# Sums of squares of the RMS norms in pairs: VectorE adds two fp32 squares, TensorE sums four tiles instead of eight

**Profile.** How to read it: one execution, slowest core, us unless ns; L and a number is a source line. 1 busy time by engine, 2 the same in 40 slices (tenths; PEclk the granted TensorE clock), 3 DMA queues, 4 the chain that set the end, 5 groups by cost and what they waited for, 6 DMA issues and landing times.

```text
span 2430.6 us, 41118 instructions; the slowest of 8 cores (2421.6 to 2430.6 us)
## 1 busy us (share of the span) xinstructions
PE 2343.7 (96%) x13522; PEld 1270.1 (52%) x13522; DVE 1250.8 (51%) x1956; ACT 882.8 (36%) x1613; POOL 745.3 (31%) x977
## 2 busy tenths in 40 slices
PE   5789999999999998999999999999999999999998
PEld 3334444456665444455565544445666644446665
DVE  3665555347745673354453554354674476443324
ACT  3654525333223231344244343453332323232223
POOL 3233223233433331233233322322333243222321
PEclk8899999999999998999999999999999999999999
DMA  9355677685565553665777677677655555455551
GB/s 205 72 75 73 85 99 93 88 121 74 68 76 69 74 70 43 78 88 78 96 96 93 82 93 88 88 94 109 78 70 70 70 70 70 63 79 92 88 100 71
DMA packets 196590, 205.96 MB, mean 85 GB/s; under 512 B 7624, under 2 KB 186992, under 8 KB 196356
## 3 DMA queue, kind: packets, MB, share of 16 engines
q0 software_dynamic: 181056, 179.58, 58.0%
q1 hardware_dynamic: 15044, 23.68, 3.3%
q10 hardware_dynamic: 288, 0.09, 0.0%
HBM read 373.97 MB, written 10.89 MB: 158 GB/s over the span
## 4 chain that ended last, share of the span: by engine, by line
PE 90%; issue 3%; DVE 3%; DMA 2%; ACT 2%; POOL 1%; ACTq 0%; DVEq 0%; SPq 0%; POOLq 0%
PE ps L783 71%; PE ps L698 4%; PE ps L561 2%; PE ps L621 2%; PE ps L598 2%; PE ps L646 2%; PE ps L679 2%; PE ps L721 1%; DVE TR L1511 1%; DMA TR<-x_s 1%; PE ps L815 1%; PE ps L663 0%; DMA ring<-w_in 0%; PE ps L532 0%; PE ps L629 0%
## 5 line engine op out<-in xcount | busy, mean ns | idle before, releaser
L783 PE MATMUL ps<-HT,ring 128*128 128x512 bf16 (+3 forms) x5120 | 932.8, 341 | 1.7 <-DVE X L1584 1.0
L783 PE MATMUL ps<-XN,ring 128*128 128x512 bf16 (+2 forms) x5088 | 925.4, 338 | 0.6 <-ACT RT L1116 0.6
L783 PEld LDWEIGHTS ps<-HT,ring 128*128 128x128 bf16 x5120 | 495.9, 98 | 404.0 <-issue 17.2
L783 PEld LDWEIGHTS ps<-XN,ring 128*128 128x128 bf16 x5088 | 496.1, 98 | 398.4 <-issue 4.6
L1818 POOL TENSOR_TENSOR HT<-RT 128x512 bf16<-128x512 f32 (+2 forms) x480 | 455.4, 953 | 392.4 <-ACT RT L1116 385.0
L1116 ACT ACTIVATE RT<-ps 128x347 f32<-128x347 f32 (+2 forms) x640 | 324.9, 512 | 646.3 <-PE ps L783 605.5
L1584 DVE TENSOR_TENSOR X<-X,ps 128x512 f32<-128x512 f32 (+3 forms) x640 | 367.8, 581 | 269.0 <-PE ps L783 263.3
L1709 POOL DMA_DIRECT2D ring<-ffn_w x128 | 116.4, 909 | 653.1 <-PE ps L783 521.3
L1591 DVE TENSOR_TENSOR HT<-RT 128x512 bf16<-128x512 f32 (+2 forms) x160 | 103.0, 644 | 413.1 <-ACT RT L1116 412.6
L907 ACT ACTIVATE SQ<-X 128x512 bf16<-128x512 f32 x240 | 142.7, 622 | 98.7 <-PE ps L561 84.5
L1511 DVE TENSOR_TENSOR TR<-TR 128x526 f32<-128x526 f32 (+3 forms) x160 | 137.7, 861 | 12.9 <-POOL TR L1802 3.0
(11 more groups left out here) (242 smaller groups left out, 1606.3 us busy)
## 6 DMA issues: line engine op xcount, KB each, us to landing
ring<-ffn_w POOLq DMA_DIRECT2D x128, 1024.0 KB, 11.3
ring<-w_in POOLq DMA_DIRECT2D x28, 1024.0 KB, 11.5
ring<-w_out POOLq DMA_DIRECT2D x14, 1024.0 KB, 11.3
X<-x_p SPq DMA_DIRECT2D x8, 1024.0 KB, 13.4
y_p<-XBUF SPq DMA_DIRECT2D x24, 256.0 KB, 3.0
y_p<-RT SPq DMA_DIRECT2D x8, 256.0 KB, 2.4
XNT<-st_pool SPq DMA_DIRECT2D x4, 480.0 KB, 10.7
pool_s<-st_pool SPq DMA_DIRECT2D x2, 896.0 KB, 17.9
```

The lines of the kernel that those rows point to most:

```text
L783: mm = handle.matmul(PS[b][:, 0:N], W[:, k, mi * 128:(mi + 1) * 128], rhs, start=(k == 0), stop=(k == 7))
```

**Old kernel.**

| What | Value |
|---|---|
| time, median of 2 runs | 2432.08 us (2431.19 to 2432.97) |
| the profiled execution's own time | 2432.16 us |
| span of its slowest core | 2430.6 us (the cores: 2421.6 to 2430.6) |
| mean granted TensorE clock of the cores | 0.984 to 0.988 |
| TensorE busy | 2343.7 us, 96% |
| VectorE busy | 1250.8 us, 51% |
| ScalarE busy | 882.8 us, 36% |
| GpSimd busy | 745.3 us, 31% |

**Computes.**

```python
def rmsnorm(x, g):
    xf = x.astype(jnp.float32)
    y = xf * lax.rsqrt(jnp.mean(xf * xf, axis=-1, keepdims=True) + EPS)
    return (y * g.astype(jnp.float32)).astype(x.dtype)

for layer in range(DEPTH):                      # DEPTH = 4, D_MODEL = 1024
    g = norm_mix[layer]
    if layer % 2 == 0:   # gated spatial mixing beside conv + linear recurrence, w_in, w_out
        yp, _, cp, hp = even_mixer(rmsnorm(xp, g), zero_conv, zero_h, *prm)
    else:                # trailing means over 2/4/8/16 positions, four linear maps
        yp, pp = multi_pool(rmsnorm(xp, g), zero_hist, 0, pool_w[o], pool_b[o], pool_scale[o])
    xp = xp + yp
    xp = xp + channel_mlp(rmsnorm(xp, norm_ffn[layer]), ffn_w1[layer], ffn_w2[layer])
y_prompt = rmsnorm(xp, norm_final)
```

**Modification.** In every mixer and MLP norm of a prompt tile except those of layer 0's first two tiles, ScalarE writes the squares as fp32 into a ring of three tiles SQF. VectorE adds two neighbours into a bf16 tile of a ring of two, SQP, and TensorE sums the four pair tiles. The final norm, the samples' norms and the norms of step 0 keep eight matmuls. To make room, conv's bf16 copy goes to the part of CAT that the same head group's output overwrites later. Some places of the weaving move: the norm's Ln and Exp, the odd mixers' channel tiles, the samples' norm.

```diff
-        SQ = sb("SQ", [128, 4, 512], BF16)
-        XCB = [sb(f"XCB{i}", [128, 512], BF16) for i in range(2)]
+        SQF = sb("SQF", [128, 3, 512], F32)
+        SQP = sb("SQP", [128, 2, 512], BF16)
...
             if kind == "mix":
-                return place(l, t, x + (1.08 if t == 4 else 0.05))
+                return place(l, t, x + (1.4 if t == 4 else 0.05))
...
+        def paired(kind, l, t):
+
+            return kind != "fin" and t != 4 and not (l == 0 and t < 2)
+
+        pair_norms = [n for n in norms if paired(*n)]
+
+        def square_free(eng, kind, l, t, c):
+
+            n = 8 * pair_norms.index((kind, l, t)) + c - 3
+            if n >= 0:
+                eng.wait_ge(vPair, (*pair_norms[n // 8], n % 8 // 2))
+            else:
+                eng.wait_ge(mNorm, ("mlp", 0, 1, 7))
+
+        def pair_free(eng, kind, l, t, p):
+
+            n = 4 * pair_norms.index((kind, l, t)) + p - 2
+            if n >= 0:
+                eng.wait_ge(mNorm, (*pair_norms[n // 4], n % 4 * 2 + 1))
...
-            B, C = (T1, XCB1) if l == 0 and t < 2 and j >= 2 else (T, XCB)
-            return B[j % 2], B[2 + j % 2], B[4 + j % 2], B[6 + j % 2], C[j % 2]
+            B = T1 if l == 0 and t < 2 and j >= 2 else T
+            return B[j % 2], B[2 + j % 2], B[4 + j % 2], B[6 + j % 2], cat(l, t)[:, 4 + j, :]
...
+                if paired(kind, l, t):
+                    for p in range(4):
+                        yield norm_place(kind, l, t, d * (2 * p + 1) + 4.5 * d)
+                        if p == 0:
+                            ps = bank("norm", (kind, l, t), aRs, (kind, l, t, 0))
+                        pe.wait_ge(vPair, (kind, l, t, p))
+                        handle.matmul(ps[:, :], ONES[:], SQP[:, p % 2, :], start=(p == 0), stop=(p == 3)).then_inc(
+                            *mNorm.up((kind, l, t, 2 * p + 1)))
+                    return
...
-                    yield place(l, t, 1.15 + 0.3 * (2 * g + 1) + 0.5)
+                    yield place(l, t, 1.36 + 0.27 * (2 * g + 1) + 0.5)
...
+                        if paired(kind, l, t):
+                            square_free(act, kind, l, t, c)
+                            f(square_slot(kind, l, t, c), X[:, c, c0:c0 + N], AF.Square).then_inc(
+                                *aSq.up((kind, l, t, c)))
+                            continue
...
-                    yield norm_place(kind, l, t, 10 * d + 0.03)
+                    yield norm_place(kind, l, t, (12.5 if paired(kind, l, t) else 10) * d + 0.03)
...
-                                if after:
-                                    act.wait_ge(mGate, (*after, 1))
-                                elif together:
-                                    act.wait_ge(mTr, ("st", 0, 3))
-                                elif t:
-                                    act.wait_ge(mGate, (l, t - 1, j + 2, 1))
-                                elif l:
-                                    act.wait_ge(mGate, (l - 2, 3, j + 2, 1))
-                                f(xcb[:, :], xc, AF.Copy).then_inc(*aXcb.up((l, t, j)))
+                                cat_free(act, l, t)
+                                f(xcb, xc, AF.Copy).then_inc(*aXcb.up((l, t, j)))
...
+            def pair_sums(kind, l, t):
+
+                d = norm_step(kind)
+                for p in range(4):
+                    yield norm_place(kind, l, t, d * (2 * p + 1) + 1.2 * d)
+                    dve.wait_ge(aSq, (kind, l, t, 2 * p + 1))
+                    pair_free(dve, kind, l, t, p)
+                    tt(SQP[:, p % 2, :], square_slot(kind, l, t, 2 * p), square_slot(kind, l, t, 2 * p + 1),
+                       ALU.add).then_inc(*vPair.up((kind, l, t, p)))
...
-                    cat_free(l, t)
+                    dve.wait_ge(mGate, (l, t, j, 1))
                     tt(cat(l, t)[:, 4 + j, :], T[6 + j % 2], XB[:, j, 3:515], ALU.mult).then_inc(*vCat.up((l, t, 4 + j)))
...
-                    xn, at = XNF[c % 3], place(l, t, 1.15 + 0.3 * c)
+                    xn, at = XNF[c % 3], place(l, t, 1.36 + 0.27 * c)
```

More of the change, by code:

```diff
@@ L193, in build @@
         T1 = [HTR[:, 1024 * i:1024 * (i + 1)].bitcast(F32) for i in range(8)]
-        XCB1 = [RT[i][:, 0:256].bitcast(BF16) for i in range(2)]
+        SQ = SQF[:, 0:2, :].rearrange("p a n -> p (a n)").bitcast(BF16).rearrange("p (a n) -> p a n", a=4)
         XNT1 = XNR[:, 0:4096].rearrange("p (c n) -> p c n", c=8)
@@ L429, in all_x_ready, with square_slot @@
                 x_ready(eng, kind, l, t, c)
+        def paired(kind, l, t):
[11 more added lines that the diff above has]
+                eng.wait_ge(mNorm, (*pair_norms[n // 4], n % 4 * 2 + 1))
+        def square_slot(kind, l, t, c):
+            return SQF[:, (8 * pair_norms.index((kind, l, t)) + c) % 3, :]
         def sq_free(eng, kind, l, t, c):
@@ L439, in sq_free @@
             if n >= 0:
-                eng.wait_ge(mNorm, (*norms[n], c + 4))
+                eng.wait_ge(mNorm, (*norms[n], 7 if paired(*norms[n]) else c + 4))
         def place_of_x(t, c):
@@ L477, in lru_after, with cat_free @@
             return (l, t, j - 2) if j >= 2 else None
+        def cat_free(eng, l, t):
+            if l == 0 and t < 2:
+                return
+            if t:
+                eng.wait_ge(mO, (l, t - 1, 7))
+            elif l:
+                eng.wait_ge(mPool, (l - 1, 3, 7))
         def state_place(l, at, k):
@@ L662, in even @@
                         pe.wait_ge(aXcb, (l, t, j))
-                        handle.matmul(ps[:, :], WBD[:, mi, j, :], lru_bufs(l, t, j)[4][:, :], start=True, stop=True).then_inc(
+                        handle.matmul(ps[:, :], WBD[:, mi, j, :], lru_bufs(l, t, j)[4], start=True, stop=True).then_inc(
                             *mGate.up((l, t, j, mi)))
@@ L928, in norm @@
                 f(rs, b[:, 0:N], AF.Ln, bias=EPS1, scale=1.0 / D).then_inc(*aRs.up((kind, l, t, 0)))
-                yield norm_place(kind, l, t, 0.07 if t == 4 else 10 * d + 0.05)
+                yield norm_place(kind, l, t, 0.07 if t == 4 else (12.5 if paired(kind, l, t) else 10) * d + 0.05)
                 act.wait_ge(aRs, (kind, l, t, 0))
@@ L1096, in odd @@
                 for c in range(8):
-                    yield place(l, t, 1.2 + 0.3 * c)
+                    yield place(l, t, 1.41 + 0.27 * c)
                     act.wait_ge(vXn, ("mix", l, t, c))
@@ L1113, in mlp @@
                         act.wait_ge(mTr, ("st", 0, n))
-                        if n < 2:
-                            act.wait_ge(mGate, (0, 1, 2 + n, 1))
                     f(RT[n % 4][:, 0:N], PS[bank_of[("mlp", 0, key)]][:, 0:N], AF.Relu).then_inc(*aRelu.up(key))
@@ L1274, in even @@
                 for c in range(8):
-                    yield place(l, t, 1.12 + 0.06 * c)
+                    yield place(l, t, (1.36 if paired("mix", l, t) else 1.12) + 0.06 * c)
                     dve.wait_ge(aRs, ("mix", l, t, 1))
@@ L1338, in u_out @@
                     dve.wait_ge(aU, (l, t, j))
-                    cat_free(l, t)
+                    cat_free(dve, l, t)
                     tt(cat(l, t)[:, j, :], ts_, T[2 + j % 2], ALU.mult).then_inc(*vCat.up((l, t, j)))
[L1342 to L1348, removed]
             def lru_part(l, t, b, j):
@@ L1534, in odd_add @@
                 for m in range(8):
-                    yield place(l, t, 1.15 + 0.3 * (m // 2 * 2 + 1) + 0.6 + 0.05 * (m % 2))
+                    yield place(l, t, 1.36 + 0.27 * (m // 2 * 2 + 1) + 0.6 + 0.05 * (m % 2))
                     dve.wait_ge(mPool, (l, t, m))
@@ L1631, in dve_program @@
                 if l < 4:
+                    parts += [pair_sums(kind, l, t) for t in HALVES[g] for kind in ("mix", "mlp") if paired(kind, l, t)]
                     parts.append(mlp_norm(l, g, s))
@@ L1786, in odd @@
                 for c in range(8):
-                    at = place(l, t, 1.15 + 0.3 * c)
+                    at = place(l, t, 1.36 + 0.27 * c)
                     yield at - 0.02
@@ L1953, in sp_program @@
             sp.wait_ge(dOld, (1, 1))
-        vGxS = sem("vGxS")
+        vGxS, vPair = sem("vGxS"), sem("vPair")
         S_P = sb("S_P", [128, 8, 16], F32)
```

**Forecast.** The prediction took TensorE, busy for 96% of the span, to bound the kernel. From 2432.1 us it took 24.1 us for removed matmuls and added 3 us of idle time: 2411 us, range 2402 to 2428.

**Outcome.** Run time stayed within half a per cent, down by 0.27%.

The changed kernel takes 2428.13 us (median of 43 executions; the kernel before 2434.78 us, 42 executions on the same chips). The ratio is 0.9973, with a 95% interval of 0.996 to 0.9987: faster, by some 6.5 us. The forecast was 21 us. The mean of the eight cores' spans in the profiled execution went from 2426.3 to 2420.1 us. One execution's mean span scatters: over the 36 executions of the changed kernel that are behind its ratio it lay between 2417.1 and 2426.9 us, 2420.6 us on average.

The account below looks back on a forecast made before the run.

Parts of the forecast that it names:

- a removed matmul of the norm saves 0.215 us: In the MLP's full matmul stream on TensorE, one 128x512 norm matmul was priced at 0.215 us.
- The other estimate, 0.334 us by busy time: Norm matmuls priced by their own busy time, 85.5 / 256 = 0.334 us each, would save 37 us in all.
- All 24.1 us lie on the path: The 112 matmuls removed from 28 tile norms, at 0.215 us each, save 24.1 us, all on the path.
- Moved places and conv's copy cost nothing: The conv copy only changes its buffer, at a cost of 0; the prediction gave no term for moved places.
- The adds are hidden beside the MLP; TensorE idles 0.1 us for each norm, 3 us in all: Most of VectorE's 112 adds, 87 us, fall beside MLP work; TensorE idles 0.1 us per norm, 3 us in all.
- The squares wait 84.5 us for matmuls already, so they have slack: ScalarE's squares already wait 84.5 us on the norm's matmuls, so they were said to have slack.
- The add itself, 0.78 us: One VectorE add of two fp32 tiles takes 0.78 us on average, by the nearest fp32-in, bf16-out rows.
- The strongest way to slower: VectorE holds pair sums behind the pooling mixer's long windows; TensorE idles 1.5 us per norm, 28 x 1.5 = 42 us, giving 2450 us.

**Why the forecast of 21 us came to 6.5 us.**

The main cause: VectorE's time for the pair sums was not hidden. The adds take 85.8 us on VectorE. With the same adds cut to 16 of 512 columns (27.3 us; the other columns' sums left out), all waits and rings kept, the kernel ran at a ratio of 0.9929 to the kernel before in place of 0.9973, and the cores' mean span fell from 2420.1 to 2409.2 us: 10.9 of the some 17.5 us by which the change fell short of its removed matmuls.

- *TensorE bounds the kernel, and a removed matmul of the norm saves 0.215 us.* Right as a price in a full stream: at 609.96 us a remaining norm matmul starts in the changed kernel, and the MLP's next one 0.21 us later. The other estimate, 0.334 us by busy time, was rightly put aside.
- *All 24.1 us lie on the path.* Not shown in full. With eight matmuls for each norm put back, and the other moved places and conv's copy kept, the time was that of the kernel before (ratio 0.9999), so the whole effect is the pairing's. But no kernel gained more than some 17 us, with the adds cut to 16 columns.
- *Moved places and conv's copy cost nothing.* The forecast said 0 for the copy and nothing of the places; the same kernel, with eight matmuls put back, shows both free.
- *The adds are hidden beside the MLP; TensorE idles 0.1 us for each norm, 3 us in all.* This is the step that failed. TensorE's idle time rose by 15.6 us, five times the forecast (by the starts of all matmuls, on the cores with a complete record; 11.7 us by busy time on the slowest cores), and spells at the 1.2 GHz level took 2.0 us more, a term that the forecast did not have. VectorE's average share, 51%, hid that beside the pooling mixers it was busy for 13.51 of 15 us already, in the same order in which it must add pairs: at 616.75 us one wait of TensorE there was 1.48 us.
- *The squares wait 84.5 us for matmuls already, so they have slack.* Wrong too. ScalarE's idle time before squares rose to 149.7 us, 142.0 of it for pair sums, and a square that waits at the head of ScalarE's order also holds the Relus behind it. That the idle time before an operation cost nothing while its releaser was TensorE says nothing of what it costs with another releaser.
- *The add itself, 0.78 us.* Right: 0.766 us.
- *The strongest way to slower: sums behind the pooling windows, the norm ends late, 1.5 us at each of 28 norms, 2450 us.* The pair sums did stand behind the pooling windows, and the size at one place is right (1.48 and 1.47 us), but it struck in layers 1 and 3 once each, not at every norm, and TensorE waited there for a Relu behind a held-up square and not for the norm's end.

Left out of the forecast was the start of step 1 (at some 198 us), where no MLP covers the first paired norm: four matmuls 1.5 to 1.6 us apart, a granted clock of 0.73 there and 0.88 in the next 15 us where both had been 1.00. With 0.9 us to be gained by the MLP's first matmul the kernel was 2.6 us behind there, and 5.7 us behind at 390 us. With the adds cut to 16 columns it was 0.2 us ahead at 390 us, and the clock at 198 us stayed at 1.00. Of the 5.7 us the kernel with eight matmuls put back has 1.6 us as well.

Not settled: with the adds cut to 16 columns 8.9 us of extra idle time remain. Placing the sums, Ln and Exp earlier as well removes the gaps beside the MLP norm's scaled tiles (waits for X updates 1.0 us in place of 4.6) and makes others: the norms' matmuls then wait 7.8 us for pair sums, and 8.4 us remain. So the remainder is argued, not shown, to be the longer chain of square, square, add and matmul in fixed orders; that some removed matmuls had stood where TensorE waited anyway, and gave nothing back, was not tested. What a deeper ring of squares is worth by itself (0 to 3 us) stays open too.

**What to carry to other kernels.**

Work moved off a full engine must be priced in the stretch where it lands, in the order of the engine that takes it: here 58.5 us of adds on an engine that was 51% busy cost 10.9 us. Look at who stands behind the new wait in each in-order engine (a square before Relus), and do not count an operation's existing idle time as slack. When the takers' time is the cost, make the operation shorter before making buffers deeper: bf16 squares as operands of the add took the mean span from 2420.6 to 2414.7 us, and a ring of six squares in place of three on top of that to 2413.2 us.

**What the runs showed of the hardware.**

The same add of two SBUF tiles of 128x512 to bf16 took 766 ns on average with fp32 operands and 478 to 494 ns with bf16 operands (for single ones 0.69 and 0.42 us). The Trainium skill, "VectorE: DVE Perf Modes", section "The perf-mode tier table (the rule you actually need)", gives `tensor_tensor` in bf16 twice the rate of fp32; these numbers agree, but for a part that does not shrink with the operands. That part shows in the add of 16 columns: 175 ns in the median, 244 ns on average, and 0.73 us once beside busy GpSimd. So cutting columns does not take all of an operation's time off VectorE.
